# Inverse roots of the norms between stages: VectorE with Newton's iteration in place of ScalarE's root

**Profiler page.** One profiled execution on the slowest core, in us unless ns is written; L12 is line 12 of the kernel. 1 busy time (PEld: TensorE's weight loads), 2 busy tenths in 40 slices (PEclk: granted clock), 3 DMA queues, 4 the chain that ended last, 5 costly groups with the idle time before them and its releaser, 6 DMA issues.

```text
span 2440.9 us, 33155 instructions
## 1 busy us (share of the span) xinstructions
PE 2312.1 (95%) x13436; PEld 2015.0 (83%) x13437; DVE 1781.1 (73%) x2261; ACT 1321.5 (54%) x1445; POOL 0.2 (0%) x5
## 2 busy tenths in 40 slices
PE   5979999988999999999999999989899999989998
PEld 5868999987888888888888888777799989769997
DVE  2255555774889898989898989864588874568885
ACT  3353334543776777777777777744443344444333
POOL 0000000000000000000000000000000000000000
PEclk9989999998999999999999999999899999989999
DMA  4422554322999999999998999942145544224541
GB/s 184 149 104 104 188 178 155 135 87 94 363 365 346 351 355 359 361 345 360 349 361 347 362 341 357 365 171 103 68 153 188 190 163 147 104 87 152 190 183 77
DMA packets 78816, 551.80 MB, mean 226 GB/s; under 512 B 9834, under 2 KB 10632, under 8 KB 12484
## 3 DMA queue, kind: packets, MB, share of 16 engines
q1 hardware_dynamic: 76062, 541.32, 59.2%
q10 hardware_dynamic: 2598, 8.30, 1.0%
HBM read 548.54 MB, written 1.05 MB: 225 GB/s over the span
## 4 chain that ended last, share of the span: by engine, by line
PE 81%; DVE 8%; ACT 5%; DMA 4%; issue 2%; ACTq 0%; DVEq 0%
PE banks L147 23%; PE banks L149 22%; PE banks L148 22%; DVE weights_low L131 3%; DMA weight_ring<-in_moe_ff 3%; ACT weights_high L121 3%; PE banks L1633 1%; PE banks L627 1%; PE banks L403 1%; PE banks L375 1%; PE banks L2165 1%; PE banks L2196 1%; PE banks L1723 1%; PE banks L1215 1%; DVE hidden_columns_low L447 1%
## 5 line engine op out<-in xcount | busy, mean ns | idle before, releaser
L131 DVE TENSOR_TENSOR weights_low<-weight_ring,weights_high 128x2048 fp32r<-128x2048 f32 x500 | 1142.9, 2290 | 304.6 <-ACT weights_high L121 295.0
L121 ACT CAST weights_high<-weight_ring 128x2048 fp32r<-128x2048 f32 x500 | 953.5, 1908 | 145.6 <-PE banks L149 121.7
L147 PE MATMUL banks<-weights_high,hidden_columns_high 128*128 128x512 f32 (+1 forms) x1560 | 569.2, 365 | 21.1 <-DVE hidden_columns_low L2608 5.9
L149 PE MATMUL banks<-weights_high,hidden_columns_low 128*128 128x512 f32 (+1 forms) x1560 | 555.0, 356 | 0.0
L148 PE MATMUL banks<-weights_low,hidden_columns_high 128*128 128x512 f32 (+1 forms) x1560 | 554.0, 355 | 0.0
L147 PE MATMUL banks<-hidden_columns_high,weights_high 128*128 128x256 f32 x1280 | 365.9, 286 | 10.5 <-DVE statistics L564 8.6
L149 PE MATMUL banks<-hidden_columns_high,weights_low 128*128 128x256 f32 x1280 | 364.7, 285 | 0.0
L148 PE MATMUL banks<-hidden_columns_low,weights_high 128*128 128x256 f32 x1280 | 364.7, 285 | 0.0
L147 PEld LDWEIGHTS banks<-weights_high,hidden_columns_high 128*128 128x128 f32 x1560 | 300.6, 193 | 63.3 <-issue 15.2
L149 PEld LDWEIGHTS banks<-weights_high,hidden_columns_low 128*128 128x128 f32 x1560 | 299.8, 192 | 40.7
L148 PEld LDWEIGHTS banks<-weights_low,hidden_columns_high 128*128 128x128 f32 x1560 | 300.7, 193 | 35.7
(11 more groups left out here) (390 smaller groups left out, 1936.1 us busy)
## 6 DMA issues: line engine op xcount, KB each, us to landing
weight_ring<-in_moe_ff SPq DMA_DIRECT2D x336, 1024.0 KB, 5.6
weight_ring<-in_conv_ff SPq DMA_DIRECT2D x66, 1024.0 KB, 4.8
weight_ring<-in_dense_ff SPq DMA_DIRECT2D x33, 1024.0 KB, 4.8
weight_ring<-in_w_in SPq DMA_DIRECT2D x18, 1024.0 KB, 4.8
weight_ring<-in_b_w_in SPq DMA_DIRECT2D x13, 1024.0 KB, 4.8
weight_ring<-in_a_w_in SPq DMA_DIRECT2D x10, 1024.0 KB, 6.7
weight_ring<-in_cmp_w SPq DMA_DIRECT2D x8, 1024.0 KB, 4.8
weight_ring<-in_w_o SPq DMA_DIRECT2D x8, 1024.0 KB, 4.9
```

Of the source, the lines that this page charges most:

```text
L121: act.copy(self.high[:, s % PARTS, :], self.raw[:, c % RAWS, :]).then_inc(self.high_made.sem, self.high_made.one())
L131: vec.tensor_tensor(self.low[:, s % PARTS, :], self.raw[:, c % RAWS, :], f32(self.high[:, s % PARTS, :]), ALU.subtract).then_inc(self.low_ ...
L147: pe.matmul(to, lh, rh, start=first, stop=False)
L149: return pe.matmul(to, ll, rh, start=False, stop=last)
```

**Starting point.**

| what | before |
|---|---|
| time, median of 3 runs | 2439.27 us |
| the profiled execution's own time | 2442.18 us |
| its span | 2440.9 us |
| TensorE busy | 2312.1 us, 95% |
| VectorE busy | 1781.1 us, 73% |
| ScalarE busy | 1321.5 us, 54% |
| mean granted TensorE clock | 0.972 |
| chain that ended last | PE 81%, DVE 8%, ACT 5%, DMA 4%, issue 2% |

**Reference program.**

```python
def rms_norm(x, g):
    xf = x.astype(F32)
    y = xf * lax.rsqrt(jnp.mean(xf * xf, axis=-1, keepdims=True) + EPS)
    return (y * g.astype(F32)).astype(x.dtype)
...
def second_block(...):
    for i in range(DEPTH):
        a = rms_norm_2(h, pre_mix_g[i])
...
        h = h + rms_norm_2(mix, post_mix_g[i])
        f = conv_ffn(rms_norm_2(h, pre_ffn_g[i]), w_up[i], conv_w[i], conv_b[i], w_down[i])
        h = h + rms_norm_2(f, post_ffn_g[i])
        gate = jax.nn.sigmoid(rms_norm_2(h, ple_norm_g[i]) @ w_ple_gate[i])
        h = h + gate * (p[i] @ w_ple_proj[i])
    return h
```

**Patch.** The helper that makes an inverse root on VectorE from the number's bits, which one stage already used, is moved out and used at all norms between stages. ScalarE's roots there and the unused roots ahead of them are removed. The root of the attention's output norm inside the second block's layers (L2442) and those inside the two mixers of the first block stay on ScalarE.

```diff
+    def inverse_root_vector(x):
+
+        bits, y, z = STI[:, 8:10].bitcast(I32), STI[:, 10:12], stat(TT)
+        chained(vec.tensor_scalar(bits, x.bitcast(I32), 1, None, ALU.arith_shift_right))
+        chained(vec.tensor_scalar(y.bitcast(I32), bits, -1, 0x5f3759df, ALU.mult, ALU.add))
+        y = y.bitcast(F32)
+        for k in range(3):
+            chained(vec.scalar_tensor_tensor(z, y, -0.5, y, ALU.mult, ALU.mult))
+            chained(vec.tensor_tensor(z, z, x, ALU.mult))
+            chained(vec.scalar_tensor_tensor(y if k < 2 else x, z, 1.5, y, ALU.add, ALU.mult))
+
     def root_vector(ssq, width, count):
         vec.wait_ge(squared.sem, squared.at(count))
-        vec.tensor_scalar(ssq, ssq, 1.0 / width, EPS, ALU.mult, ALU.add).then_inc(averaged.sem, averaged.one())
-        vec.wait_ge(rooted.sem, rooted.at(1))
-        vec.reciprocal(ssq, ssq).then_inc(inverted.sem, inverted.one())
+        chained(vec.tensor_scalar(ssq, ssq, 1.0 / width, EPS, ALU.mult, ALU.add))
+        inverse_root_vector(ssq)
...
# norm_columns, and in the same way the memory norm and final_norm
             act.activation(scratch[:, 0, :], X[:, 0, :], ACT.Square, accum_out=ssq[:, 0:1]).then_inc(squared.sem, squared.one())
-            act.wait_ge(averaged.sem, averaged.at(1))
-            act.activation(ssq, ssq, ACT.Sqrt).then_inc(rooted.sem, rooted.one())
...
             root_vector(ssq, D, 1)
-            vec.wait_ge(inverted.sem, inverted.at(1))
...
# at the end of feed_forward and of experts, ahead of final_norm's squares, at step 16 of the branches,
# and at the end of a layer that another follows
-            act.activation(idle, idle, ACT.Sqrt).then_inc(step_a.sem, step_a.one())
...
# final_norm, vector
-            vec.wait_ge(step_a.sem, step_a.n)
...
# add_normed, scalar and vector
-                act.wait_ge(averaged.sem, averaged.at(1))
-                act.activation(total, total, ACT.Sqrt).then_inc(rooted.sem, rooted.one())
...
-                vec.tensor_scalar(total, total, 1.0 / D, EPS, ALU.mult, ALU.add).then_inc(averaged.sem, averaged.one())
-                vec.wait_ge(rooted.sem, rooted.at(1))
-                vec.reciprocal(total, total).then_inc(inverted.sem, inverted.one())
-                vec.wait_ge(inverted.sem, inverted.at(1))
+                chained(vec.tensor_scalar(total, total, 1.0 / D, EPS, ALU.mult, ALU.add))
+                inverse_root_vector(total)
```

More of the change, by code:

```diff
@@ L248, in program @@
     averaged = signal("mean_square_made")
-    inverted = signal("inverse_root_made")
     rows_v = signal("rows_scaled_vector")
@@ L1989, in scalar @@
         def scalar():
-            earlier(act, step_a)
-            act.activation(idle, idle, ACT.Sqrt).then_inc(step_a.sem, step_a.one())
             earlier(act, x_done)
             act.activation(XN[:, 0, :], X[:, 0, :], ACT.Square, accum_out=ssq[:, 0:1]).then_inc(squared.sem, squared.one())
-            act.wait_ge(averaged.sem, averaged.at(1))
-            act.activation(ssq, ssq, ACT.Sqrt).then_inc(rooted.sem, rooted.one())
             W.scalar_high(in_w[0])
@@ L2437, in branches_scalar @@
                     half_high_scalar(1, 6)
-                if s == 16:
-                    act.activation(idle, idle, ACT.Sqrt).then_inc(step_a.sem, step_a.one())
             act.wait_ge(finish_v.sem, finish_v.at(STEPS))
@@ L2549, in compressed_add_vector @@
             vec.wait_ge(gated.sem, gated.n)
[L2551 to L2560, removed]
         def gating_norm_vector():
@@ L2741, in second_layer @@
         projections(ple_w[layer], ["rows"] * 4, [copy_rows(MX, c, func=ACT.Sigmoid) for c in range(4)], gate_embedding)
-        if layer + 1 < NL:
-            act.activation(idle, idle, ACT.Sqrt).then_inc(step_a.sem, step_a.one())
     def store():
```

**Outcome.** Change in run time: +1.3%.

The changed kernel took 2472.2 us (median of four runs, 2472.07 to 2475.58), the kernel before 2441.41 us beside it (2436.83 to 2443.96): a ratio of 1.0128, 95% interval 1.0114 to 1.0141. The change made the kernel 31 us slower.

The account below looks back on a forecast made before the run. It took the root's chain on VectorE, which TensorE awaits at each norm, to count directly unless TensorE has other work: 2439.3 + 23.5 + 0.6 - 0.3 + 3, about 2466 us, 8 times in 10 between 2458 and 2474.

Parts of the forecast that it names:

- Each of 16 sites gets 1.73 us longer: At every changed norm, mean square to next operation takes 2.37 us in place of 0.64; 27.7 us over 16 sites.
- 23.5 us remain: What is left of the 27.7 us of longer chains after fillers and the embedding product hide their part.
- 0.6 us more for the memory norm: Extra cost at the memory norm, where TensorE's start waits for every chained step.
- 0.3 us given back by the table loads: Gain from ScalarE's removed table loads, small because they are made mostly while ScalarE waits.
- 1.5 us as an estimate: At three other stages, the fillers together hide 1.5 us of the longer chains.
- The removed table loads and roots give back almost nothing: On ScalarE, loads made mostly during waits; their removal is given 0.3 us.
- 3 us for stretches at the low level of the clock: Gaps ahead of the turned tiles grow to some 4 us, so TensorE's granted clock falls; 3 us added.
- The row behind it: Profile row of the kernel before: after the long gap at 24 to 32 us the granted clock was 0.60.
- A rise of 27 us in all: Whole kernel: from 2439.3 us to about 2466 us; slower was given a chance of 0.95.
- the clock term: The 3 us added for stretches where TensorE's granted clock is at its low level.
- The other side: Five root tables of 1.28 us and dummy roots of 0.20 us each vanish from the path: 2432 us; faster, chance 0.02.

Follow-up runs that it names:

- both its executions: The kernel before, unedited, profiled a first time and once more on another chip than the other three experiments; the second took 2436.76 us.

**Why the prediction was right, and which term was too small.**

The main cause: each inverse root on the path to the next stage became a chain of eleven dependent VectorE operations in place of a root, a reciprocal and two hand-overs, 2.37 us in place of 0.64 us from the mean square to its use, and TensorE waits for it. The waits add 23.2 us. TensorE's granted clock, which falls in the longer waits or right behind them, adds 11.5 us at the turned tiles, the 32 small matmuls with which TensorE turns and scales the rows behind each norm. Elsewhere the trace of the changed kernel is 4.8 us shorter; its span grew by 29.9 us.

- *Each of 16 sites gets 1.73 us longer.* Right: measured 2.37 us at the changed sites. The price goes with the number of operations: with one refinement of three operations less, the waits shrank by 0.59 us a site and the kernel took 2452.9 us. The Trainium skill, VectorE: DVE Perf Modes, section Rules for kernel authors, says of chained operations that their count is what to keep small, not their semaphores; the trace agrees on the count, with about 0.197 us for each two-element operation; no run here shows what their semaphores cost.
- *Fillers (the matmuls whose results are not used) and the embedding product hide a part, 23.5 us remain, with 0.6 us more for the memory norm and 0.3 us given back by the table loads.* Right: that sum is 23.8 us, and the waits in the trace add 23.2 us. In the parts it was off both ways: the memory norm's wait grew by 2.4 us, 0.6 more than a site as forecast, but 1.3 of the 1.8 us at the first norm were made up within its turned tiles, whose time differs between the six traces from 5.2 to 6.7 us. At the embedding norms, where the embedding product hides 1.26 us, the wait grew by 2.4 us against an expected 2.2. Where fillers were given 1.5 us as an estimate, 1.1 us was hidden at the final norm and the first layer's first norm together, 0.6 us at the second layer's first norm and nearly nothing elsewhere.
- *The removed table loads and roots give back almost nothing.* Right, and shown: with ScalarE's roots and loads all kept and the chain made as long by nine operations whose results are not used, the kernel took 2474.9 us against 2472.2. (The trace has eight table loads fewer, 32 in place of 40, where the prediction counted five.) One load in each layer that had been made early is now made on demand, at the attention's output norm: in the second layer VectorE waits 1.27 us there in place of 0.27, and TensorE, busy with other products, loses nothing.
- *3 us for stretches at the low level of the clock.* Too small, and this is the step that failed: the mechanism was named, its size was not worked out site by site. The row behind it, 0.60 between 24 and 32 us, lies within a wait and shows that the clock falls there; it prices nothing that runs behind one. Six of the nine later groups of turned tiles ran at a granted clock of 0.60 to 0.69 in place of 1.00 and took 5.4 to 6.1 us in place of 3.7 to 3.8, 11.5 us in all. With more unused matmuls in those waits and the same chains, all nine were back at 3.8 us and the kernel at 2464.9 us, 7.3 us less. The Trainium skill, TensorE: Matmul & The Clock Gate, section HAM oscillation — how this bites in real kernels, describes the like for bursts of matmuls parted by waits for transfers: the clock falls in the wait and the next burst starts at the slow one. The trace agrees at the two longest waits, of 4.04 us for VectorE's chain, where the granted clock is 0.75 in the wait; at the other four, of 1.96 to 2.22 us, it is 1.00 in the wait and falls within the tiles.
- *A rise of 27 us in all.* Measured 31. That it fell short by 4 us and not by the clock term's 8.5 is in part luck. The changed kernel's trace is 6.1 us shorter in the experts' stage: 2.8 us of this is a stretch at the low clock behind the experts' tiles that the kernel before has in both its executions and the changed one has not, and 3.1 us is what those two executions differ by in that stage. Elsewhere it is 1.3 us longer, mostly because stretches at the low clock lie otherwise: 1.5 us less behind the dense norm's tiles, 1.5 us more behind those of the first layer's first norm.
- *The other side, vanished loads that pay while fillers cover the chains:* no part of it was seen. The longer fillers did cover the gaps, but here they only kept the clock up: TensorE's next useful matmul still waited for the chain, and the kernel stayed 22 us above the one before that ran beside it (2464.9 against 2443.1).

**What to carry to other kernels.**

Moving a small function to the engine that needs its result saves two hand-overs, but it pays only if the new chain is shorter than the old round trip: here two hand-overs, a root and a reciprocal took 0.64 us, about as long as three dependent two-element operations of 0.197 us. Price each site by its wait, and then add the clock: look at what TensorE runs right behind the longer wait, and reckon that at the lower level too. The table loads made while ScalarE waited cost nothing that could be measured here, and taking them away bought nothing.

**What the runs showed of the hardware that was not expected.**

The third refinement cost 19.3 us where its 16 x 0.59 us make 9.4: leaving it out shortened the chain by a quarter and took 8.3 of the clock's 11.5 us with it. At the embedding norms the tiles ran at 0.69 behind an idle time of 2.2 us and at 1.00, in the shorter chain, behind one of 1.0 us. The length of the gap right ahead does not settle it, though: in the changed kernel the experts' tiles ran at 0.69 behind 1.96 us, and the dense norm's at 1.00 behind 2.07 us. And keeping TensorE busy in one gap moved the fall to the next: behind the embedding norm's tiles a wait of 1.89 us left the clock at 1.00 in the changed kernel, and with the longer filler ahead of the tiles the products behind the same wait ran at 0.66. What decides it no run here shows, so the clock's part of such a change could not have been read off the lengths of the waits alone.
